# One 66-row float32 product for a head's scores and decay, in a hybrid encoder trunk on Trainium2

## The chip, the cores and the metric

The kernel runs on 1 core of one Trainium2 chip. The metric is device time in microseconds (us). The engines are PE (TensorE, the matrix products), DVE (VectorE), ACT (ScalarE), POOL (GpSimd) and SP (SyncE, which here only issues DMAs). Data lie in on-chip tiles of 128 partitions ("rows" below), matrix products land in 8 PSUM banks of 128 rows and 512 float32 columns.

## The reference

Two layers over 256 tokens of width 1024. Each layer is a normalisation, a mixer with three parallel branches, a second normalisation and a feed-forward part (dense in layer 0, top 2 of 8 experts in layer 1). The branch that the change touches is the forgetting attention, 8 heads of width 64:

```python
log_f = jax.nn.log_sigmoid(f_logit + b_f)
F = jnp.cumsum(log_f, axis=1).transpose(0, 2, 1)
...
s = jnp.einsum('bhqd,bhkd->bhqk', qb, kh) * scale          # scale = 1/8
s = s + (Fqb[..., :, None] - F[..., None, :])
s = jnp.where(k_pos[None, :] <= q_pos[:, None], s, -jnp.inf)
p = jax.nn.softmax(s, axis=-1)
return jnp.einsum('bhqk,bhkd->bhqd', p, vh)
```

So a score of query q and key k is a product over 64 values plus F[q] - F[k], the accumulated log decay of the head. The other branches are a short gated convolution and a chunked gated linear attention (GLA).

## The kernel before

**Weights and panels.** The mixer of a layer (`mixer` in the block of each engine) goes through 23 panels (`panels_of`, line 56): k, q, v, cqk, cv, cr, u, cg, bg, then gates and projections of the branches, then the output. A panel is a product of the 256 tokens' activations with 1024 x 512 (or 512 x 512) weights. The weights arrive in units of 1 MB on SP's queue (6 slots), ACT rounds a unit to a high part (`split_unit`, line 605, the copy in line 613), DVE forms the low part (line 957), both into 3 slots. PE takes three products for each float32 one (`mm3`, lines 1474 to 1476: high by high, high by low, low by high). Consecutive panels take turns in two pairs of PSUM banks; a panel may start when the panel two before has been copied out (`evac_act`, `evac_dve`).

**The order of the work** is written out by hand, for every engine. On PE (end of its `mixer`): panel 0 (k), the narrow product for the decay logits and the GLA's low rank part (`narrow`), panel 1 (q), `decay_logits` (the GLA's), and then, ahead of each panel p from 2 on, `head_scores(p - 3)`, `head_transpose(p - 4)` and `head_values(p - 5)` as far as these heads exist. So one head's scores stand ahead of each of the panels 3 to 10, and the transposes of a head's probabilities stand behind the next head's scores. ACT and DVE do the head's softmax between their weight splits: DVE masks and takes the maximum (`scores`, line 1090), ACT the exponentials (`exps`, line 684), DVE the normalisation (`normalise`, lines 1102 to 1104).

**Queries and keys** are copied out of PSUM by ACT, 128 rows x 1024 columns each, into `kT` (line 637) and `qT` (line 650). Two heads share a column block: the even one lies in rows 0 to 63, the odd one in rows 64 to 127. ACT's copy of the queries stands behind the exponentials of the GLA's decay (lines 645 to 648), which wait for a chain on DVE (lines 1008 to 1016).

**The decay.** DVE makes F as 8 rows of 256 (`f_sum`, line 992), rounds it to a high part, takes the low part and negates both (`f_parts`, lines 993 to 997). POOL sends these rows by eight small DMAs (lines 545 and 546) to `f_query` and `f_key`, in which each head has 4 rows at row 0, 32, 64 or 96: F high, F low, 1, 1 against 1, 1, -F high, -F low. The ones were set once, at the start (lines 533 and 534).

**A head's scores** (`head_scores`) are, for each of the two blocks of 128 queries, a float32 product over 64 rows (line 1577), with 128 key columns for the first block and 256 for the second, and on top of it in the same PSUM bank a product over the 4 decay rows (line 1578):

```python
r, m, g = (h % 2) * DH, h // 2, 32 * (h % 4)
for t, cols in ((0, slice(0, P)), (1, slice(P, 3 * P))):
    pe.matmul(ps[:, bank, cols], qT[r:r + DH, m, q], kT[r:r + DH, m, 0:nk], start=True, stop=False)
    ins = pe.matmul(ps[:, bank, cols], f_query[g:g + 4, h // 4, q], f_key[g:g + 4, h // 4, 0:nk],
                    start=False, stop=True)
```

Of the kernel before, what the change touches and what calls it, by code (L numbers as in the profile page):

```python
# [22 lines left out]
def hybrid_trunk(nc, x, gain, mix_w, small_w, params, b_f, w_a2, dense_gu, dense_w2, router_w, moe_gu, moe_w2, out):  # L23
# [5 lines left out]
    P = 128  # L29
    S, D = x.shape[1], x.shape[2]  # L30
# [55 lines left out]
    with ctx:  # L86
        def sb(name, shape, dt=F32, c=ctx):
            return c.enter_context(nc.sbuf_tensor(name, shape, dt))

        def sem(name):  # L90
            return ctx.enter_context(nc.semaphore(name))
# [46 lines left out]
        mix = ExitStack()  # L138
        qT = sb("qT", [P, 4, S], c=mix)
        kT = sb("kT", [P, 4, S], c=mix)  # L140
        vA = sb("vA", [P, TT, WB], c=mix)
        oa_hi = sb("oa_hi", [P, 4, S], F32R, c=mix)
        oa_lo = sb("oa_lo", [P, 4, S], F32R, c=mix)
        obc_hi = sb("obc_hi", [P, 4, S], F32R, c=mix)
        obc_lo = sb("obc_lo", [P, 4, S], F32R, c=mix)
        probs = sb("probs", [P, 2, 3 * P], c=mix)
        f_query = sb("f_query", [100, 2, S], F32R, c=mix)
        f_key = sb("f_key", [100, 2, S], F32R, c=mix)
        f_sum = merged[0:HA, 4, :]
        f_parts = sb("f_parts", [HA, 4, S], F32R, c=mix)  # L150
        logf = merged[0:HA, 2, :]
# [36 lines left out]

        attC = qT[:, :, :].rearrange("p a t -> p (a t)")
        states = kT[:, 0:3, :].rearrange("p a t -> p (a t)").rearrange("p (n m e) -> p n m e", n=3, m=NPAIR)  # L190
        oC = vA[:, :, :].rearrange("p a t -> p (a t)")
# [56 lines left out]
        x_rows = nc.dram_tensor("x_rows", [NROW + 2 * S, D], F32).ap()  # L248
        y_rows = nc.dram_tensor("y_rows", [YROW + 1, D], F32).ap()


# [21 lines left out]
        s_aTc, s_ln, s_rows, s_fone = sem("s_aTc"), sem("s_ln"), sem("s_rows"), sem("s_fone")  # L273
        s_frow = [sem(f"s_frow{j}") for j in range(2)]
        gain0_loaded = sem("gain0_loaded")
# [199 lines left out]
        def _(pool):  # L475
# [56 lines left out]

            pool.memset(f_query[:, :, :].bitcast(F32), 1.0).then_inc(s_fone, 1)
            pool.memset(f_key[:, :, :].bitcast(F32), 1.0).then_inc(s_fone, 1)
            pool.wait_ge(s_fone, 2)

            for l in range(L):
                if l > 0:
                    inverse_root(2 * l)
                    pool.wait_ge(g_lin, l)  # L540
                pool.dma_start(wa2[:, :], w_a2[l]).then_inc(wa2_loaded, 16)
                pool.wait_ge(s_rows, 3 * (l + 1))
                for j in range(2):
                    for i in range(2):
                        pool.dma_start(f_query[i:97 + i:32, j, :], f_parts[4 * j:4 * j + 4, i, :]).then_inc(s_frow[j], 16)
                        pool.dma_start(f_key[2 + i:99 + i:32, j, :], f_parts[4 * j:4 * j + 4, 2 + i, :]).then_inc(s_frow[j], 16)
                pool.wait_ge(g_ms, l + 1)
                pool.tensor_tensor(ors[:, :], oss[:, :], mhalf[:, 0:2 * HC], ALU.pow).then_inc(g_rstd, 1)
                inverse_root(2 * l + 1)
                if l == 0:  # L550
                    pool.memset(zeros[:, :], 0.0).then_inc(rows_zero, 1)
                    pool.wait_ge(rows_zero, 1)
                    for e in range(NE):
                        pool.dma_start(x_rows[e * CAP:(e + 1) * CAP, :], zeros[:, :]).then_inc(zero_rows, 16)
                    pool.dma_start(y_rows[YROW:YROW + 1, :], zeros[0:1, :]).then_inc(zero_rows, 16)
# [28 lines left out]
        def _(act):  # L584
# [30 lines left out]
            def mixer(l):  # L615
# [19 lines left out]
                if l == 1:  # L635
                    act.wait_ge(zero_rows, 16 * (NE + 1))
                act.copy(kT[:, :, :].rearrange("p a t -> p (a t)"), banks(0 if G0 % 2 == 0 else 2, 2)).then_inc(evac_act, 1)
                split_to(units_until(G0 + 2) + 1)
# [10 lines left out]
                done(1)  # L649
                act.mul(qT[:, :, :].rearrange("p a t -> p (a t)"), banks(2 if G0 % 2 == 0 else 0, 2), DH ** -0.5).then_inc(evac_act, 1)  # L650

# [269 lines left out]
        def _(dve):  # L921
# [38 lines left out]
            def mixer(l, ahead):  # L960
# [19 lines left out]
                ins.then_inc(s_split, 1)  # L980
                split_to(units_until(G0 + 1))

                dve.wait_ge(prm_loaded, 16)
# [8 lines left out]
                link(dve.tensor_tensor_scan(out=f_sum, data0=ones8, data1=logf, initial=0.0, op0=ALU.mult, op1=ALU.add))  # L992
                dve.tensor_copy(f_parts[:, 0, :], f_sum).then_inc(s_rows, 1)
                dve.wait_ge(s_rows, 3 * l + 1)
                dve.tensor_tensor(f_parts[:, 1, :], f_sum, f32(f_parts[:, 0, :]), ALU.subtract).then_inc(s_rows, 1)
                dve.wait_ge(s_rows, 3 * l + 2)
                dve.tensor_scalar(f_parts[:, 2:4, :], f32(f_parts[:, 0:2, :]), -1.0, None, ALU.mult).then_inc(s_rows, 1)
                split_to(units_until(G0 + 2))
# [6 lines left out]
                log_sigmoid_prep(lg[0], lg[1], lg[2]).then_inc(g_neg, 1)  # L1005
                split_to(units_until(G0 + 2) + 1)
                dve.wait_ge(g_ln, l + 1)
                link(dve.tensor_tensor(lg[0], lg[1], lg[2], ALU.subtract))
# [462 lines left out]
        def _(pe):  # L1471
# [25 lines left out]
            def mixer(l):  # L1497
# [5 lines left out]
                def panel(p):  # L1503
# [3 lines left out]
                    if p >= 2:  # L1507
                        who = EVAC[p - 2]
                        pe.wait_ge(evac_act if who == "act" else evac_dve, evacuated(g - 2, who))
                    if name == "proj10":  # L1510
                        pe.wait_ge(b_out, l + 1)
# [50 lines left out]
                def head_scores(h):  # L1562
                    a = l * HA + h
                    if h == 0:
                        pe.wait_ge(s_frow[0], 64 * (l + 1))
                        pe.wait_ge(evac_act, evacuated(G0 + 1, "act"))
                        pe.wait_ge(g_neg, l + 1)
                    if h == 4:
                        pe.wait_ge(s_frow[1], 64 * (l + 1))
                    if h >= 2:  # L1570
                        pe.wait_ge(a_max, a - 1)
                    r, m, g = (h % 2) * DH, h // 2, 32 * (h % 4)
                    bank = BX + h % 2
                    for t, cols in ((0, slice(0, P)), (1, slice(P, 3 * P))):
                        q = slice(t * P, (t + 1) * P)
                        nk = (t + 1) * P
                        pe.matmul(ps[:, bank, cols], qT[r:r + DH, m, q], kT[r:r + DH, m, 0:nk], start=True, stop=False)  # L1577
                        ins = pe.matmul(ps[:, bank, cols], f_query[g:g + 4, h // 4, q], f_key[g:g + 4, h // 4, 0:nk],  # L1578
                                        start=False, stop=True)
                    ins.then_inc(a_score, 1)  # L1580
# [416 lines left out]
```

## Time and profile before

| what | us |
|---|---|
| median of the 3 timed runs | 1553.32 |
| lowest and highest of them | 1553.14, 1556.81 |
| the profiled execution, its own time | 1556.84 |
| its span in the trace | 1555.2 |
| PE busy | 1502.0 |
| DVE busy | 1103.8 |
| ACT busy | 916.1 |
| POOL busy | 68.9 |

All times inside the trace are those of the one profiled execution, counted from the start of its span; its own time is 1.6 us more than the span. A busy time is the sum of an engine's instructions without overlap. Layer 0's mixer fills about 15 to 279 us, its dense part 287 to 479, layer 1's mixer 487 to 753, and the experts the rest.

### The profile page before, as it was taken

The page shows a single profiled execution, that of the slowest core. Times are in us where ns is not written, and L with a number is a line of the kernel's source. Part 1 is how long each engine was busy: PE and PEld are TensorE (multiplying, and loading weights), DVE is VectorE, ACT ScalarE, POOL GpSimd, SP SyncE. Part 2 cuts the span into 40 slices and gives each one's busy share as a digit, 9 for nine tenths or more (in the row PEclk, how much of TensorE's full clock was granted, in tenths as well). Part 3 has the DMA queues.
Part 4 walks back from the last instruction along what each step waited for, and adds up shares of the span by engine and source line. Part 5 has one row for each costly group of instructions (what it writes and reads, how often), then busy time and mean ns, then how long its engine had stood idle before and what let it go on. Part 6 is the DMA issues. An engine that isn't in the chain of part 4 may idle for free.

```text
span 1555.2 us, 22300 instructions
## 1 busy us (share of the span) xinstructions
PE 1502.0 (97%) x8692; PEld 1303.7 (84%) x8692; DVE 1103.8 (71%) x970; ACT 916.1 (59%) x848; POOL 68.9 (4%) x101
## 2 busy tenths in 40 slices
PE   7999999899998999999899999999999999999995
PEld 7889999899998889999778787887878878787884
DVE  5546466444445646565678898888888889888886
ACT  5544444433333653535377777777777777777773
POOL 4000000200000100000010000000000000000200
PEclk9999999899999999999999999999999999999998
DMA  7544343755526444442897998989989899998991
GB/s 319 190 148 150 136 163 126 308 202 179 186 81 244 164 152 146 137 162 66 327 347 308 369 422 340 396 345 379 423 317 413 343 383 383 350 420 345 369 423 64
DMA packets 60733, 417.02 MB, mean 268 GB/s; under 512 B 7248, under 2 KB 7344, under 8 KB 12416
## 3 DMA queue, kind: packets, MB, share of 16 engines
q1 hardware_dynamic: 54864, 397.43, 65.7%
q0 software_dynamic: 5808, 18.73, 3.1%
q8 instruction: 43, 0.70, 0.2%
q14 instruction: 18, 0.15, 0.0%
HBM read 405.06 MB, written 11.01 MB: 268 GB/s over the span
## 4 chain that ended last, share of the span: by engine, by line
PE 95%; DVE 2%; issue 1%; ACT 1%; DMA 1%; POOL 0%; POOLq 0%; DVEq 0%; ACTq 0%
PE ps L1474 30%; PE ps L1476 29%; PE ps L1475 29%; PE ps L1805 1%; PE ps L1577 1%; PE ps L1602 1%; PE ps L1578 1%; DMA merged<-in_gain 1%; DVE hn L940 0%; PE ps L1588 0%; PE ps L1812 0%; POOL rstd L493 0%; DVE xs_lo L1269 0%; DVE w_lo L1241 0%; ACT w_hi L801 0%
## 5 line engine op out<-in xcount | busy, mean ns | idle before, releaser
L1241 DVE TENSOR_TENSOR w_lo<-raw,w_hi 128x2048 fp32r<-128x2048 f32 x261 | 598.2, 2292 | 94.7 <-ACT w_hi L801 88.9
L801 ACT CAST w_hi<-raw 128x2048 fp32r<-128x2048 f32 x260 | 497.9, 1915 | 197.6 <-PE ps L1476 197.6
L1474 PE MATMUL ps<-act_hi,w_hi 128*128 128x256 f32 x1120 | 321.5, 287 | 1.5 <-DVE act_lo L948 1.5
L1475 PE MATMUL ps<-act_lo,w_hi 128*128 128x256 f32 x1120 | 319.1, 285 | 0.0
L1476 PE MATMUL ps<-act_hi,w_lo 128*128 128x256 f32 x1120 | 319.0, 285 | 0.0
L1474 PE MATMUL ps<-w_hi,xs_hi 128*128 128x512 f32 x708 | 284.6, 402 | 11.1 <-DVE xs_lo L1269 8.0
L957 DVE TENSOR_TENSOR w_lo<-raw,w_hi 128x2048 fp32r<-128x2048 f32 x80 | 182.7, 2290 | 145.3 <-ACT w_hi L613 145.2
L1476 PE MATMUL ps<-w_hi,xs_lo 128*128 128x512 f32 x708 | 277.1, 391 | 0.0
L1475 PE MATMUL ps<-w_lo,xs_hi 128*128 128x512 f32 x708 | 276.4, 390 | 0.0
L613 ACT CAST w_hi<-raw 128x2048 fp32r<-128x2048 f32 x80 | 152.3, 1908 | 165.6 <-PE ps L1476 162.8
L1474 PEld LDWEIGHTS ps<-act_hi,w_hi 128*128 128x128 f32 x1120 | 217.1, 194 | 5.3 <-issue 2.6
L1475 PEld LDWEIGHTS ps<-act_lo,w_hi 128*128 128x128 f32 x1120 | 217.3, 194 | 0.4
L1476 PEld LDWEIGHTS ps<-act_hi,w_lo 128*128 128x128 f32 x1120 | 216.9, 194 | 0.0
L1474 PEld LDWEIGHTS ps<-w_hi,xs_hi 128*128 128x128 f32 x708 | 133.2, 188 | 38.4 <-DVE xs_lo L1269 9.7
L1476 PEld LDWEIGHTS ps<-w_hi,xs_lo 128*128 128x128 f32 x708 | 133.0, 188 | 28.7
L1475 PEld LDWEIGHTS ps<-w_lo,xs_hi 128*128 128x128 f32 x708 | 133.4, 188 | 25.4
L1185 DVE TENSOR_TENSOR w_lo<-raw,w_hi 128x2048 fp32r<-128x2048 f32 x32 | 73.3, 2292 | 92.2 <-ACT w_hi L743 92.2
L1474 PE MATMUL ps<-w_hi,eh_hi 128*128 128x512 f32 x348 | 136.9, 394 | 0.0
L1476 PE MATMUL ps<-w_hi,eh_lo 128*128 128x512 f32 x348 | 136.0, 391 | 0.0
L1475 PE MATMUL ps<-w_lo,eh_hi 128*128 128x512 f32 x348 | 135.7, 390 | 0.0
L743 ACT CAST w_hi<-raw 128x2048 fp32r<-128x2048 f32 x32 | 60.9, 1904 | 106.6 <-PE ps L1476 106.6
L1474 PEld LDWEIGHTS ps<-w_hi,eh_hi 128*128 128x128 f32 x348 | 65.4, 188 | 15.5 <-issue 2.2
(312 smaller groups left out, 1697.1 us busy)
## 6 DMA issues: line engine op xcount, KB each, us to landing
raw<-in_moe_gu SPq DMA_DIRECT2D x174, 1024.0 KB, 9.2
raw<-in_moe_w SPq DMA_DIRECT2D x88, 1024.0 KB, 9.0
raw<-in_mix_w SPq DMA_DIRECT2D x80, 1024.0 KB, 4.9
raw<-in_dense_gu SPq DMA_DIRECT2D x22, 1024.0 KB, 4.9
raw<-in_dense_w SPq DMA_DIRECT2D x11, 1024.0 KB, 4.9
x_rows<-zeros POOLq DMA_DIRECT2D x8, 512.0 KB, 9.1
xtok<-x_rows POOLq DMA_DIRECT2D x7, 512.0 KB, 8.1
y_rows<-yrow POOLq DMA_DIRECT2D x7, 512.0 KB, 8.9
```

The lines of the kernel that those rows point to most:

```text
L613: act.copy(w_hi[:, u % SRING, :], raw[:, u % MRING, :]).then_inc(m_hi, 1)
L743: act.copy(w_hi[:, t, :], raw[:, slot, :]).then_inc(d_hi[t], 1)
L801: act.copy(w_hi[:, slot, :], src).then_inc(e_hi[t], 1)
L957: dve.tensor_tensor(w_lo[:, u % SRING, :], raw[:, u % MRING, :], f32(w_hi[:, u % SRING, :]), ALU.subtract).then_inc(m_lo, 1)
L1185: dve.tensor_tensor(w_lo[:, t, :], raw[:, slot, :], f32(w_hi[:, t, :]), ALU.subtract).then_inc(d_lo[t], 1)
L1241: dve.tensor_tensor(w_lo[:, slot, :], raw[:, 3 * t + fs, :] if src is None else src, f32(w_hi[:, slot, :]), ALU.subtract).then_inc(e_lo[t], 1)
L1474: pe.matmul(o, a_hi, b_hi, start=start, stop=False, skip_group_check=True)
L1475: pe.matmul(o, a_hi, b_lo, start=False, stop=False, skip_group_check=True)
L1476: return pe.matmul(o, a_lo, b_hi, start=False, stop=stop, skip_group_check=True)
L1577: pe.matmul(ps[:, bank, cols], qT[r:r + DH, m, q], kT[r:r + DH, m, 0:nk], start=True, stop=False)
L1578: ins = pe.matmul(ps[:, bank, cols], f_query[g:g + 4, h // 4, q], f_key[g:g + 4, h // 4, 0:nk], start=False, stop=True)
L1602: pe.matmul(ps[r:r + DH, BO, 0:S], vA[:, 0, v], probsT[:, 0:S], start=True, stop=False)
```

## The change

The decay becomes two more rows of the score product. `qh` and `kh` replace `qT` and `kT`: each of the 8 heads has a block of 256 columns of its own, its 64 values in rows 0 to 63. Row 64 is F in `qh` and 1 in `kh`, row 65 is 1 in `qh` and -F in `kh`, all in float32. `f_query`, `f_key` and `f_parts` are gone, and `head_scores` has one product over 66 rows where it had two.

ACT copies only the even heads (64 rows, 1024 columns), DVE the odd ones, from PSUM rows 64 to 127 to tile rows 0 to 63; PE waits for them by a new semaphore (`s_odd`) ahead of panels 2 and 3 and ahead of the first head. POOL sets rows 64 and 65 of both tiles to 1 in every layer, since the tiles share memory with others. The decay sums and their negative go to a DRAM tensor (`f_rows`) by two DMAs and, after a wait, back into row 64 of `qh` and row 65 of `kh` by two more, all of POOL's queue.

```diff
-        qT = sb("qT", [P, 4, S], c=mix)
-        kT = sb("kT", [P, 4, S], c=mix)
+        qh = sb("qh", [P, HA, S], c=mix)
...
+        kh = sb("kh", [P, HA, S], c=mix)
...
-        f_query = sb("f_query", [100, 2, S], F32R, c=mix)
-        f_key = sb("f_key", [100, 2, S], F32R, c=mix)
...
-        f_parts = sb("f_parts", [HA, 4, S], F32R, c=mix)
+        f_neg = merged[0:HA, 5, :]
...
+        f_rows = nc.dram_tensor("f_rows", [2, HA * S], F32).ap()
...
# POOL
-            pool.memset(f_query[:, :, :].bitcast(F32), 1.0).then_inc(s_fone, 1)
-            pool.memset(f_key[:, :, :].bitcast(F32), 1.0).then_inc(s_fone, 1)
-            pool.wait_ge(s_fone, 2)
...
             for l in range(L):
                 if l > 0:
                     inverse_root(2 * l)
+                    pool.wait_ge(zero_rows, 16 * (NE + 1))
+                    pool.wait_ge(n_rstd, TT * (2 * l + 1))
+                pool.memset(qh[DH:DH + 2, :, :], 1.0).then_inc(s_fone, 1)
+                pool.wait_ge(s_fone, 2 * l + 1)
+                pool.memset(kh[DH:DH + 2, :, :], 1.0).then_inc(s_fone, 1)
+                if l > 0:
                     pool.wait_ge(g_lin, l)
                 pool.dma_start(wa2[:, :], w_a2[l]).then_inc(wa2_loaded, 16)
-                pool.wait_ge(s_rows, 3 * (l + 1))
-                for j in range(2):
-                    for i in range(2):
-                        pool.dma_start(f_query[i:97 + i:32, j, :], f_parts[4 * j:4 * j + 4, i, :]).then_inc(s_frow[j], 16)
-                        pool.dma_start(f_key[2 + i:99 + i:32, j, :], f_parts[4 * j:4 * j + 4, 2 + i, :]).then_inc(s_frow[j], 16)
+                pool.wait_ge(s_fone, 2 * (l + 1))
+                pool.wait_ge(s_rows, 2 * (l + 1))
+                pool.dma_start(f_rows[0:1, :].rearrange("a (h t) -> (a h) t", t=S), f_sum).then_inc(s_fout, 16)
+                pool.dma_start(f_rows[1:2, :].rearrange("a (h t) -> (a h) t", t=S), f_neg).then_inc(s_fout, 16)
+                pool.wait_ge(s_fout, 32 * (l + 1))
+                pool.dma_start(qh[DH:DH + 1, :, :].rearrange("p h t -> p (h t)"), f_rows[0:1, :]).then_inc(s_frow, 16)
+                pool.dma_start(kh[DH + 1:DH + 2, :, :].rearrange("p h t -> p (h t)"), f_rows[1:2, :]).then_inc(s_frow, 16)
...
# ACT
-                act.copy(kT[:, :, :].rearrange("p a t -> p (a t)"), banks(0 if G0 % 2 == 0 else 2, 2)).then_inc(evac_act, 1)
+                act.copy(kh[0:DH, 0::2, :], banks(0 if G0 % 2 == 0 else 2, 2)[0:DH, :].rearrange(
+                    "p (a t) -> p a t", t=S)).then_inc(evac_act, 1)
...
-                act.mul(qT[:, :, :].rearrange("p a t -> p (a t)"), banks(2 if G0 % 2 == 0 else 0, 2), DH ** -0.5).then_inc(evac_act, 1)
+                act.mul(qh[0:DH, 0::2, :], banks(2 if G0 % 2 == 0 else 0, 2)[0:DH, :].rearrange(
+                    "p (a t) -> p a t", t=S), DH ** -0.5).then_inc(evac_act, 1)
...
# DVE
                 split_to(units_until(G0 + 1))
+                dve.wait_ge(m_used, units_until(G0))
...
+                dve.tensor_copy(kh[0:DH, 1::2, :], banks(0 if G0 % 2 == 0 else 2, 2)[DH:P, :].rearrange(
+                    "p (a t) -> p a t", t=S)).then_inc(s_odd, 1)
...
-                dve.tensor_copy(f_parts[:, 0, :], f_sum).then_inc(s_rows, 1)
-                dve.wait_ge(s_rows, 3 * l + 1)
-                dve.tensor_tensor(f_parts[:, 1, :], f_sum, f32(f_parts[:, 0, :]), ALU.subtract).then_inc(s_rows, 1)
-                dve.wait_ge(s_rows, 3 * l + 2)
-                dve.tensor_scalar(f_parts[:, 2:4, :], f32(f_parts[:, 0:2, :]), -1.0, None, ALU.mult).then_inc(s_rows, 1)
+                dve.sem_inc(s_rows, 1)
+                dve.tensor_scalar(f_neg, f_sum, -1.0, None, ALU.mult).then_inc(s_rows, 1)
...
                 split_to(units_until(G0 + 2) + 1)
+                dve.wait_ge(m_used, units_until(G0 + 1))
+                dve.tensor_scalar(qh[0:DH, 1::2, :], banks(2 if G0 % 2 == 0 else 0, 2)[DH:P, :].rearrange(
+                    "p (a t) -> p a t", t=S), DH ** -0.5, None, ALU.mult).then_inc(s_odd, 1)
                 dve.wait_ge(g_ln, l + 1)
...
# PE
+                        if p < 4:
+                            pe.wait_ge(s_odd, 2 * l + p - 1)
...
-                        pe.wait_ge(s_frow[0], 64 * (l + 1))
+                        pe.wait_ge(s_frow, 32 * (l + 1))
...
+                        pe.wait_ge(s_odd, 2 * (l + 1))
...
-                        pe.matmul(ps[:, bank, cols], qT[r:r + DH, m, q], kT[r:r + DH, m, 0:nk], start=True, stop=False)
-                        ins = pe.matmul(ps[:, bank, cols], f_query[g:g + 4, h // 4, q], f_key[g:g + 4, h // 4, 0:nk],
-                                        start=False, stop=True)
+                        ins = pe.matmul(ps[:, bank, cols], qh[0:DH + 2, h, q], kh[0:DH + 2, h, 0:nk], start=True, stop=True)
```

## Rows read from the trace of the kernel before

**Rows 1.** Page, part 1: busy time, share of the span, instructions of each engine.
```profile
PE 1502.0 (97%) x8692; PEld 1303.7 (84%) x8692; DVE 1103.8 (71%) x970; ACT 916.1 (59%) x848; POOL 68.9 (4%) x101
```

**Rows 2.** Layer 0's heads: length; busy PE, PEld, DVE, ACT, POOL; clock; DMA share.
```profile
53.20:162.00 108.80, 108.80 (x727) 94.84 (x725) 60.68 (x103) 53.60 (x73) 0.00 (x0) 1.00 0.45 155
```

**Rows 3.** Timeline of PE, second head of layer 0: start us, duration us, engine, line.
```profile
66.69 0.28 PE L1476 MATMUL ps<-act_hi,w_lo 128*128 128x256 f32 x1
66.90 0.48 PE L1577 MATMUL ps<-kT,qT 64*128 64x128 f32 x2
67.32 0.32 PE L1578 MATMUL ps<-f_key,f_query 4*128 4x128 f32 x1
67.57 0.70 PE L1577 MATMUL ps<-kT,qT 64*128 64x256 f32 x2
68.19 0.38 PE L1578 MATMUL ps<-f_key,f_query 4*128 4x256 f32 x1
68.50 0.55 PE L1588 MATMUL ps<-ident,probs 128*128 128x128 f32 x3
```

**Rows 4.** Timeline of PE, transposes behind a panel without scores.
```profile
160.73 0.28 PE L1476 MATMUL ps<-obc_hi,w_lo 128*128 128x256 f32 x1
160.85 0.49 PE L1588 MATMUL ps<-ident,probs 128*128 128x128 f32 x3
```

**Rows 5.** Timeline of PE, a head's values: full-height products with 64 stationary columns.
```profile
81.98 0.65 PE L1602 MATMUL ps<-raw,vA 128*64 128x256 f32 x2
82.46 0.38 PE L1603 MATMUL ps<-raw,vA 128*64 128x128 f32 x2
```

**Rows 6.** Timeline of PE, eight full-height float32 products of 128 columns (GLA).
```profile
195.19 1.95 PE L1647 MATMUL ps<-raw,qT 128*128 128x128 f32 x16
197.06 0.44 PE L1655 MATMUL ps<-kT,raw 64*64 64x128 f32 x4
```

**Rows 7.** Timelines of DVE: waits in layer 0, and a 1024-column operation from PSUM.
```profile
30.09 0.47 DVE L988 TENSOR_SCALAR merged<-ps,bf 8x256 f32<-8x256 f32 x1 [4.11 <-PE ps L1476]
...
44.70 2.28 DVE L957 TENSOR_TENSOR w_lo<-raw,w_hi 128x2048 fp32r<-128x2048 f32 x1
47.42 0.69 DVE L1008 TENSOR_TENSOR hn<-hn 128x512 f32<-128x512 f32 x1 [0.44 <-ACT hn L641]
...
610.72 1.22 DVE L1048 TENSOR_TENSOR raw<-raw,ps 128x1024 f32<-128x1024 f32 x1 [0.47 <-PE ps L1476]
```

**Rows 8.** Timeline of ACT: its copy of the queries in layer 0.
```profile
51.94 1.00 ACT L650 ACTIVATE qT<-ps 128x1024 f32<-128x1024 f32 x1
```

**Rows 9.** Timeline of PE: the last products ahead of the first head.
```profile
53.05 0.39 PE L1475 MATMUL ps<-w_lo,act_hi 128*128 128x512 f32 x1
53.27 0.39 PE L1476 MATMUL ps<-w_hi,act_lo 128*128 128x512 f32 x1
```

**Rows 10.** Timelines of POOL: the first decay DMA, and a memset of 1024 columns.
```profile
36.17 0.60 POOL L545 DMA_DIRECT2D f_query<-f_parts  x1 [16.79 <-DVE f_parts L997]
...
283.22 0.95 POOL L551 MEMSET zeros<- 128x1024 f32 x1
```

**Rows 11.** View of tile f_key: its eight DMAs from issue to landing.
```profile
DMA to landing us min/median/max: 1.6/3.4/4.8
```

**Rows 12.** DMA view: count, KB each, median us from issue to landing.
```profile
y_rows<-zeros POOLq DMA_DIRECT2D x1, 4.0 KB, 20.1
```

**Rows 13.** Timeline, last head of layer 1: end of its normalisation, start of its transposes.
```profile
631.39 0.35 DVE L1104 TENSOR_SCALAR probs<-probs,rs 128x256 f32<-128x256 f32 x1
...
633.86 0.27 PE L1588 MATMUL ps<-ident,probs 128*128 128x128 f32 x1
```

**Rows 14.** Stretch of layer 1's first normalisation (columns as in rows 2).
```profile
479.00:487.00 8.00, 3.56 (x18) 2.73 (x18) 4.91 (x7) 4.53 (x7) 2.60 (x3) 0.79 0.62 257
```

**Rows 15.** Groups of PE's stationary loads: busy us, mean ns, idle before.
```profile
L1475 PEld LDWEIGHTS ps<-act_lo,w_hi 128*128 128x128 f32 x1120 | 217.3, 194 | 0.4
...
L1577 PEld LDWEIGHTS ps<-kT,qT 64*128 64x128 f32 x64 | 9.4, 185 | 4.6 <-issue 2.1
```

More of the change, by code:

```diff
@@ L187, in hybrid_trunk @@
         assert at[0] <= 3 * UN
-        attC = qT[:, :, :].rearrange("p a t -> p (a t)")
-        states = kT[:, 0:3, :].rearrange("p a t -> p (a t)").rearrange("p (n m e) -> p n m e", n=3, m=NPAIR)
+        attC = qh[:, 0:4, :].rearrange("p a t -> p (a t)")
+        states = kh[:, 0:3, :].rearrange("p a t -> p (a t)").rearrange("p (n m e) -> p n m e", n=3, m=NPAIR)
         oC = vA[:, :, :].rearrange("p a t -> p (a t)")
@@ L273, in hybrid_trunk @@
         s_aTc, s_ln, s_rows, s_fone = sem("s_aTc"), sem("s_ln"), sem("s_rows"), sem("s_fone")
-        s_frow = [sem(f"s_frow{j}") for j in range(2)]
+        s_fout, s_frow, s_odd = sem("s_fout"), sem("s_frow"), sem("s_odd")
         gain0_loaded = sem("gain0_loaded")
@@ L981, in mixer @@
                 split_to(units_until(G0 + 1))
+                dve.wait_ge(m_used, units_until(G0))
+                if l == 1:
+                    dve.wait_ge(zero_rows, 16 * (NE + 1))
+                dve.tensor_copy(kh[0:DH, 1::2, :], banks(0 if G0 % 2 == 0 else 2, 2)[DH:P, :].rearrange(
+                    "p (a t) -> p a t", t=S)).then_inc(s_odd, 1)
                 dve.wait_ge(prm_loaded, 16)
@@ L1564, in head_scores @@
                     if h == 0:
-                        pe.wait_ge(s_frow[0], 64 * (l + 1))
+                        pe.wait_ge(s_frow, 32 * (l + 1))
                         pe.wait_ge(evac_act, evacuated(G0 + 1, "act"))
+                        pe.wait_ge(s_odd, 2 * (l + 1))
                         pe.wait_ge(g_neg, l + 1)
-                    if h == 4:
-                        pe.wait_ge(s_frow[1], 64 * (l + 1))
                     if h >= 2:
                         pe.wait_ge(a_max, a - 1)
-                    r, m, g = (h % 2) * DH, h // 2, 32 * (h % 4)
                     bank = BX + h % 2
```

## The prediction, made before the change was run

> **What bounds the kernel now.** I read the busy shares of the page first: TensorE is busy for 1502.0 us of the 1555.2 us span [rows 1]. That is a whole-kernel average, so the next view is the table of stretches over the two stages that hold the attention heads. In the first of them (53.2 to 162 us) TensorE is busy for 108.80 of 108.80 us at a granted clock of 1.00, VectorE for 60.68, ScalarE for 53.60, and the DMA engines for 0.45 [rows 2]; the second, layer 1's (526.3 to 636), reads alike. So in both stages the time is the sum of TensorE's steps, and a step that is removed there is worth its full length as long as no other engine comes last.
>
> The third view is the order of instructions on TensorE around one head [rows 3]. The reader should look at start times, since durations overlap. The last product of the panel starts at 66.69, the head's four score operations at 66.90, 67.32, 67.57 and 68.19, the following transposes at 68.50. From 66.69 to 68.50 are 1.81 us. Where a panel is followed by transposes without scores between, the same distance is 0.12 (160.73 to 160.85, [rows 4]). **A head's scores thus cost 1.81 - 0.12 = 1.69 us.** There are 8 heads in each of 2 layers: 16 x 1.69 = 27.0 us, all of it in stages where TensorE never rests.
>
> Why so much: a float32 product runs as two passes. In full-height form (128 rows) 256 columns take 82.46 - 81.98 = 0.48 us from start to start [rows 5], and eight products of 128 columns take 197.06 - 195.19 = 1.87, 0.23 each [rows 6]. The score products have 64 rows and take 0.42 (128 columns) and 0.62 (256), the decay products have 4 rows and take 0.25 and 0.31 [rows 3]. Each of the four holds some 0.15 to 0.2 us more than its columns ask for, and before the first there are 0.21 instead of 0.12. The height changes at every one of them: 128, 64, 4, 64, 4, 128 rows. I read the surplus as the price of changing the height: the next stationary operand isn't loaded while the product before still runs.
>
> **The change part by part.**
>
> *The decay products go (16 x 2).* Their steps are 0.25 + 0.31 = 0.56 us a head [rows 3], 9.0 us in all, on the path.
>
> *The score products get 66 rows.* No row of before shows a product of 66 rows. One bound is the 64-row price, 0.42 + 0.62 with the 0.09 before them: then only the 9.0 us are gained. The other is the full-height price [rows 5, 6]: 0.22 to 0.23 for 128 columns, 0.45 to 0.48 for 256 (the 0.48 holds a change to 64 stationary columns), no 0.09 ahead: 0.67 to 0.71 a head. I take 0.70, since 66 rows don't fit in the lower half and the neighbours on both sides are full-height products, so no height changes at all. The gain is 1.69 - 0.70 = 0.99 a head, 15.8 us over 16. The Trainium skill, TensorEngine Tiling, Available Configurations and Key Properties, lists heights of 128, 64 and 32 rows and says that changing the mode drains the engine; 66 rows would be in the 128 mode, and by that page the sum would be the 15.8.
>
> *The odd heads are copied by VectorE (2 operations a layer).* One of 128x1024 out of PSUM takes 1.22 us [rows 7], and I take that for 64x1024. ScalarE's copies keep their 1024 columns and so their length. The copy of the keys falls in the 4.11 us in which VectorE waits for the narrow product anyway [rows 7], and costs nothing; the cover is 2.9 us wider than needed. The three f_parts operations become one, 0.5 us less of VectorE, before weight splits that wait for ScalarE: nothing. **The copy of the queries has less cover.** It stands between the split at 44.70 and the operation at 47.42, which had waited 0.44 for ScalarE [rows 7]. It puts some 1.15 us in a hole of 0.44, so the decay chain of the linear attention is late by 0.7, with ScalarE's exponentials behind it, and ScalarE's own query copy, 51.94 to 52.94 [rows 8], ends at about 53.65. TensorE would want it at 53.27 + 0.22 (the spacing of 53.05 and 53.27) = 53.5 [rows 9]. That is a new stall of 0.15 to 0.25 us once a layer; **-0.4 us in all** is charged. Behind it ScalarE's and VectorE's splits and the copy of v shift by the same 0.7, and the head's softmax with them, which has a panel of 12 us to end in.
>
> *The decay rows go through DRAM.* Eight small DMAs on POOL's queue a layer become two writes, a wait, and two reads. The first issue, now at 36.17 [rows 10], can come a little earlier, about 35.5, since two VectorE operations are gone ahead of it. Two issues of 0.6 (to 36.7), a landing of x, two issues (1.2), a landing of y: the rows are there by 37.9 + x + y at most. Small transfers of this kind landed in 1.6 to 4.8 us [rows 11]; with 4.8 twice it is 47.5, and TensorE asks at 53.27 + 0.12 = 53.4. 5.9 us of cover are left; cost nothing. If the cover were gone, each further us would stall TensorE in both layers.
>
> *POOL's memsets.* Two of 2x2048 now stand ahead of the small weight's DMA in every layer. A memset of 1024 columns took 0.95 us [rows 10], so 1.9 each, 3.8 together against 1.0 in layer 0 before. POOL then waits 16.79 us for the decay sums [rows 10], in layer 1 longer still; hidden. The weight that they delay is asked for only after the second panel.
>
> *The softmax has less room.* The transposes of a head follow the next head's scores, so they are asked for 1 us earlier. The tightest I found is the last head of layer 1: its normalisation ends at 631.39 + 0.35 = 631.74 and the transposes start at 633.86 [rows 13]. Of 2.1 us some 1.1 are left. Nothing is charged. *New waits on TensorE* for the odd copies of the keys come a panel (12 us) after the copy.
>
> **The sum:** -9.0 (decay products) - 6.8 (height changes around the scores) + 0.4 (query copy) = **-15.4 us**. The profiled execution took 1556.84 us, so it would be 1541.4; the three timed runs have their median at 1553.32, 3.5 below it, and against that the same sum gives 1537.9. The runs span 3.7 us. TensorE's granted clock is a mean 0.79 around layer 1's normalisation [rows 14], that is, it is at the 1.2 GHz level for part of it after the engine's rest, and where such a stretch ends differs; I add 1.5 us to each end of the range for that.
>
> **The rivals.**
>
> (1) *Only the decay products' own steps are gained*: a 66-row product keeps the price of a 64-row one, because a partial height isn't loaded ahead. For it: every product of less than 128 rows in rows 3 shows the surplus. Against it: both passes of one product, which share a height, show none. 9.0 - 0.4 = 8.6 gained, 1544.7 us.
>
> (2) *Loads aren't hidden within one set of rows.* Then each of the four passes waits for its own load, 0.18 us [rows 15]: 0.67 + 4 x 0.18 = 1.39 a head, 0.30 gained x 16 = 4.8, less 0.4 is 4.4: 1548.9 us, within 0.3%. Against it: the full-height panels show products each 0.12 apart with a load of 0.19 for each [rows 4, 15], so loads there are hidden. The Trainium skill, TensorE: Matmul & The Clock Gate, What overlaps and what doesn't, states it so: a load overlaps running products only where the row group differs. This case's trace disagrees where full-height products follow each other.
>
> (3) *Slower: the decay rows arrive too late.* Place: the first head's wait on TensorE in each layer. From 37.9 + x + y = 53.4 on, x + y of 15.5, it stalls; it eats the whole gain at (15.4 / 2) more, 23.2, and gives slower by over 0.3% at 25.6. For it: a 4 KB transfer of POOL's queue took 20.1 us to land [rows 12], though behind eight of 512 KB, and weights of 1 MB are streaming at the time. Against it: those landed in under 5 us beside the same stream. At 20.1 twice the stall is 24.7 a layer: 49.4 - 15.4 = +34.0, 1587.3 us.
>
> (4) *The change doesn't do what it says*: the 66 rows are built as a 64-row and a 2-row product, which is the sequence of now. Then only the query copy counts: +0.4, 1553.7 us. Nothing in the source asks for it.
>
> **How the numbers follow.** Chances: forecast 0.77, (1) 0.14, (2) 0.04, (3) 0.03, (4) 0.02. About 0.3% (4.7 us) is what a measurement of this kernel can tell from no change. Faster: forecast and (1), 0.91; same: (2) and (4), 0.06; slower: (3), 0.03. The predicted time is the forecast's, 1537.9. Its own range takes the gain from 15.0 to 16.3 and the 1.5 of the clock, 1535.5 to 1540. To hold 8 in 10 and something for misjudged prices it reaches to (1): low 1535.0, high 1545.0.
>
> **What the changed profile would show.** Right: score products "66*128", 32 fewer small ones; from a panel's last product to the transposes some 0.8 us instead of 1.81, the three after each other at 0.12, then about 0.22 and 0.45; TensorE at 100% in the head stages; VectorE's 64x1024 copies of some 1.2 us, one in the wait ahead of the narrow result, the other ahead of the chain, and a short stall of TensorE at the first head put down to ScalarE. (1) would show 0.42 and 0.62 as before, (2) equal gaps before every pass, (3) an idle TensorE at about 53 us released by a DMA. The forecast would be wrong, too, if the softmax came last at the transposes, which would show as stalls released by VectorE's normalisation.

## The result and the profile after

The changed kernel takes 1535.43 us in the median of its 4 runs (1534.21 to 1537.2), the kernel before 1553.98 in 4 runs: ratio 0.9876, 95% interval 0.9859 to 0.9892, some 19 us gained. The forecast was 15.4 us, with a range from 8.3 to 18.3 below the shown median of 1553.32; the interval of the ratio, 17 to 22 us, lies around its favourable end. The measured gain, 1553.98 - 1535.43 = 18.55 us, is just outside that range, larger than the forecast by 3.2. (The time itself is 0.4 us inside the low end of 1535.0, which was counted from a median 0.7 us lower.) The direction and the removal of the steps around the scores came as predicted, the amount did not. Over the runs of this study up to and with the first padding experiments the means are 1554.15 us (52 runs of before) and 1535.56 (12 runs of the changed kernel), 18.6 apart with a standard error of 0.4. With 27 more runs of before, taken with the last experiments, its mean is 1554.02, and the two are 18.5 apart.

The page's first lines after the change:

```profile
span 1532.9 us, 22236 instructions
...
PE 1480.1 (97%) x8660; PEld 1292.1 (84%) x8660; DVE 1108.1 (72%) x970; ACT 916.1 (60%) x848; POOL 70.1 (5%) x95
```

The view of the new score line: first and last start, then the forms.

```profile
L1587 PE MATMUL ps<-kh,qh x64: 272/363/382, 53.3 to 605.7; 66*128 66x128 f32 x32, 66*128 66x256 f32 x32
```

The order on TensorE around the second head of layer 0, against [rows 3] (the four passes of the two products are merged into one line):

```profile
65.43 0.28 PE L1486 MATMUL ps<-act_hi,w_lo 128*128 128x256 f32 x1
65.55 0.82 PE L1587 MATMUL ps<-kh,qh 66*128 66x128 f32 x4
66.20 0.49 PE L1596 MATMUL ps<-ident,probs 128*128 128x128 f32 x3
66.45 0.47 PE L1484 MATMUL ps<-w_hi,act_hi 128*128 128x512 f32 x1
```

From the panel's last product to the transposes are now 66.20 - 65.43 = 0.77 us, where there were 1.81. The first score product starts 0.12 behind the panel, as the transposes did in [rows 4], and the four passes take 0.65. The three transposes got shorter, too: 66.45 - 66.20 = 0.25 where 68.50 to 68.81 were 0.31.

The first head of layer 0, against [rows 9]:

```profile
52.81 0.39 PE L1486 MATMUL ps<-w_hi,act_lo 128*128 128x512 f32 x1
53.30 0.89 PE L1587 MATMUL ps<-kh,qh 66*128 66x128 f32 x4
53.84 0.47 PE L1484 MATMUL ps<-act_hi,w_hi 128*128 128x256 f32 x1
54.15 0.28 PE L1485 MATMUL ps<-act_lo,w_hi 128*128 128x256 f32 x1
```

Here 0.49 lie between panel and head instead of 0.23, the stall of the query copy. VectorE and ScalarE show where it comes from (against [rows 7, 8]; timelines, layer 0):

```profile
26.72 1.23 DVE L990 COPY kh<-ps 64x1024 f32<-64x1024 f32 x1 [0.40 <-PE ps L1486]
...
46.55 1.23 DVE L1015 TENSOR_SCALAR qh<-ps 64x1024 f32<-64x1024 f32 x1
47.70 0.68 DVE L1018 TENSOR_TENSOR hn<-hn 128x512 f32<-128x512 f32 x1
```
```profile
52.20 1.00 ACT L654 ACTIVATE qh<-ps 64x1024 f32<-64x1024 f32 x1
```

ScalarE's copy ends at 53.20, and TensorE starts at 53.30. The other two paths, POOL's timeline (against [rows 10]) and the last head of layer 1 (against [rows 13]):

```profile
17.70 1.81 POOL L537 MEMSET qh<- 2x2048 f32 x1
19.57 1.80 POOL L539 MEMSET kh<- 2x2048 f32 x1
...
35.19 0.53 POOL L545 DMA_DIRECT2D f_rows<-merged  x1 [13.35 <-DVE merged L1004]
...
38.09 0.50 POOL L549 DMA_DIRECT2D kh<-f_rows  x1
```
```profile
611.52 0.35 DVE L1114 TENSOR_SCALAR probs<-probs,rs 128x256 f32<-128x256 f32 x1
...
612.89 0.27 PE L1596 MATMUL ps<-ident,probs 128*128 128x128 f32 x1
```

The last read of the decay rows is issued at 38.09 and lands 3.8 us later, 11 us before the first head; the softmax keeps 1.0 us.

**Where the 22.4 us between the two profiled executions lie.** The table gives the time between starts of the same products of TensorE (in us; a head stage reaches from the last panel product ahead of the first head to the first one behind the eighth). "Again" is another execution of the kernel before. The stages that are left out agree within 0.03.

| stage | before | again | after | padded in both layers |
|---|---|---|---|---|
| first panel to first head, layer 0 | 38.35 | 37.88 | 37.88 | 38.35 |
| head stage, layer 0 | 101.76 | 101.78 | 93.38 | 101.86 |
| dense part, first step | 25.15 | 24.53 | 22.98 | 25.13 |
| first panel to first head, layer 1 | 39.45 | 37.88 | 37.89 | 39.43 |
| head stage, layer 1 | 101.75 | 101.76 | 93.38 | 101.86 |
| experts | 781.38 | 781.81 | 780.59 | 781.33 |

The head stages give 8.38 + 8.37 = 16.75. The other four rows hold the same work, apart from the copies and the decay rows off TensorE, and 0.47 + 2.17 + 1.56 + 0.79 = 5.0 us between them; 0.6 more lie behind the last product. The clock column shows why. This is the dense part's first step and layer 1 up to its first head (length; busy PE, PEld, DVE, ACT, POOL; clock; DMA share), before and after:

```profile
287.50:312.90 25.40, 25.36 (x193) 25.26 (x193) 11.96 (x9) 9.80 (x7) 2.28 (x5) 0.90 1.02 391
486.90:526.60 39.70, 39.70 (x268) 37.02 (x268) 24.12 (x31) 22.97 (x24) 4.51 (x8) 0.96 0.46 160
```
```profile
278.70:301.90 23.20, 23.20 (x193) 23.07 (x194) 11.89 (x9) 9.80 (x7) 2.20 (x5) 1.00 1.02 397
475.80:514.20 38.40, 38.28 (x269) 35.55 (x269) 25.71 (x31) 22.53 (x24) 2.76 (x6) 1.00 0.47 166
```

Both stages follow a rest of TensorE (a normalisation). Before, a part of each runs at the 1.2 GHz level (mean 0.90 and 0.96), after the change none.

### The profile page after: what moved, and what is told of

Same layout as the page of the kernel before. It is cut to its first block, busy times and chain, and to the rows that moved or that the text cites. A ratio compares the mean times of both kernels' runs of the same rounds, so it can differ in the third digit from the quotient of the medians.

```text
span 1532.9 us, 22236 instructions
## 1 busy us (share of the span) xinstructions
PE 1480.1 (97%) x8660; PEld 1292.1 (84%) x8660; DVE 1108.1 (72%) x970; ACT 916.1 (60%) x848; POOL 70.1 (5%) x95
## 4 chain that ended last, share of the span: by engine, by line
PE 95%; DVE 3%; issue 1%; ACT 1%; DMA 1%; POOL 0%; POOLq 0%; DVEq 0%; ACTq 0%
PE ps L1484 30%; PE ps L1486 30%; PE ps L1485 30%; PE ps L1813 1%; PE ps L1587 1%; PE ps L1610 1%; DMA merged<-in_gain 1%; DVE hn L945 0%; DVE w_lo L1251 0%; PE ps L1820 0%; PE ps L1596 0%; DVE xs_lo L1279 0%; DVE act_lo L953 0%; ACT w_hi L806 0%; PE ps L1829 0%
```

## The experiments

**The kernel before, against itself.**

> The kernel before, against itself. Two theories for the 3 to 4 us by which the gain exceeds the forecast. Clock theory: how long TensorE stays at the 1.2 GHz level after its three rests differs from run to run of one and the same kernel; then the runs here spread over 2 to 4 us, time and mean granted clock fall on one line, and the ratio is 1.000 within 0.15%. Mechanism theory: the runs of one kernel agree within 0.5 us at one clock.

1553.93 us median in 11 runs (1553.15 to 1556.9), ratio 0.9998 (0.9989 to 1.0007). The profiled run, 1554.39 us, has the head stages of before within 0.02 and other values in the rows after the rests (table). So one kernel spreads over 4 us, and the trace puts this spread where the clock is low. Times and clocks go together, though not on one line: of the runs of before, the eight at a mean granted clock of 0.989 took 1556.4 to 1557.1 us, the six at 0.993 took 1552.6 to 1553.6. The clock theory holds for the spread.

**The changed kernel again**, twice.

> The changed kernel again. At equal mean granted clock the difference to before should be what TensorE's steps say: 16 heads at 1.09 us each less two stalls of 0.33, 16.8 us (17.0 to 17.5 if the steps outside the heads gained too). The rest of the 22.5 us between the two profiled executions (5.5) should go with the clock: ratio 0.9885 to 0.9892. If the whole difference belongs to the change, the ratio is 0.9860 at equal clock.

> The changed kernel once more, for the yardstick: 8 runs so far lay at 1534.15 to 1537.2, mean 1535.3. Luck theory: the mean of more runs moves towards 1537.4 (16.8 under the mean of before's 37 runs, 1554.2). Place theory: it stays at 1535.3 within 0.5.

1534.76 (ratio 0.9877, 0.9861 to 0.9893) and 1536.18 (0.9889, 0.9874 to 0.9904). The head stages are 93.36 or 93.37 in each trace. The ratio is below what was expected from the steps and a clock that evens out (0.9885 to 0.9892) the first time and inside that range the second; the means, 1535.0 and 1536.1, neither stay put nor reach 1537.4. This left open whether the rest of the gain is luck.

**The score product over 64 rows.** This leaves the decay out of the scores.

```diff
-ins = pe.matmul(ps[:, bank, cols], qh[0:DH + 2, h, q], kh[0:DH + 2, h, 0:nk], start=True, stop=True)
+ins = pe.matmul(ps[:, bank, cols], qh[0:DH, h, q], kh[0:DH, h, 0:nk], start=True, stop=True)
```

> The changed kernel with the score product over rows 0 to 63 alone (the decay is left out of the scores). Height-change theory: a change on the way in and one on the way out, none between the two products: from the panel's last product to the transposes 0.21 + 0.22 + 0.62 = 1.05 us instead of 0.78, +0.27 a head, +4 us in all against the changed kernel. Partial-height theory (a product of 64 rows or less is never loaded ahead): 0.21 + 0.42 + 0.62 = 1.25, +7.5 us. Neither: 0.78, no difference, and 66 rows are nothing special.

1542.82 us, ratio 0.992 (0.9903 to 0.9937). Two rows fewer cost 7 us in the mean. TensorE's timeline:

```profile
65.66 0.28 PE L1486 MATMUL ps<-act_hi,w_lo 128*128 128x256 f32 x1
65.87 0.92 PE L1587 MATMUL ps<-kh,qh 64*128 64x128 f32 x4
66.72 0.55 PE L1596 MATMUL ps<-ident,probs 128*128 128x128 f32 x3
```

66.72 - 65.66 = 1.06 us, the 1.05 of the height-change theory; partial height by itself would have shown 1.25. The time alone would have spoken for the partial-height theory (+7.5). But the head stages are 95.87, 2.5 us longer each, and that is 5.0 of the 7. The other 2 are left to the stages behind rests: in the trace the dense part's first step takes 25.70 instead of 22.98 and layer 1 up to its first head 39.76 instead of 37.89.

The single passes show where a change is paid. In the kernel before, the two passes of a 64-row product of 128 columns start 0.22 us apart:

```profile
66.90 0.37 PE L1577 MATMUL ps<-kT,qT 64*128 64x128 f32 x1
...
67.12 0.27 PE L1577 MATMUL ps<-kT,qT 64*128 64x128 f32 x1
```

At full height two such passes are 0.11 apart (0.23 for a product, [rows 6]). In the 64-row kernel the second product's first pass starts 66.20 - 65.87 = 0.33 us behind the first product's:

```profile
66.20 0.38 PE L1587 MATMUL ps<-kh,qh 64*128 64x256 f32 x1
```

That is one long distance of 0.22 and one of 0.11. So the price of a change sits partly ahead of the first pass behind it and partly after that pass, and a second 64-row product without a change pays none.

**The 66 rows split into 64 and 2**, the same result with the two products of before.

```diff
-ins = pe.matmul(ps[:, bank, cols], qh[0:DH + 2, h, q], kh[0:DH + 2, h, 0:nk], start=True, stop=True)
+pe.matmul(ps[:, bank, cols], qh[0:DH, h, q], kh[0:DH, h, 0:nk], start=True, stop=False)
+ins = pe.matmul(ps[:, bank, cols], qh[DH:DH + 2, h, q], kh[DH:DH + 2, h, 0:nk], start=False, stop=True)
```

> The changed kernel with each 66-row product split into one over rows 0 to 63 and one over rows 64 and 65, the same result. Height-change theory: five changes again, and two passes in the small product too: 0.21 + 0.42 + 0.42 + 0.62 + 0.62 = 2.3 us from panel to transposes, +1.5 a head, +24 us. If only the number of products and their columns counted: +0.66 a head, +10.5 us.

**Every 66-row product twice**: the same diff with rows 0 to 65 in both products, so that scores and decay count double.

> The changed kernel with every 66-row product done twice into the same bank (the scores and the decay are doubled): as many products and columns as the 64 + 2 split, without a change of height. Height-change theory: +0.66 a head, +10.5 us against the changed kernel, and some 13 us below the split. If a second product in the same bank or a partial height costs by itself: as slow as the split.

The split: 1562.21 us, ratio 1.0051 (1.0034 to 1.0067), slower than before. Twice 66 rows: 1546.86, ratio 0.9951 (0.9935 to 0.9968). Both have as many products, passes and columns. Split first, then twice 66 rows:

```profile
66.87 0.28 PE L1486 MATMUL ps<-act_hi,w_lo 128*128 128x256 f32 x1
67.08 0.49 PE L1587 MATMUL ps<-kh,qh 64*128 64x128 f32 x2
67.49 0.48 PE L1588 MATMUL ps<-kh,qh 2*128 2x128 f32 x2
67.91 0.70 PE L1587 MATMUL ps<-kh,qh 64*128 64x256 f32 x2
68.53 0.69 PE L1588 MATMUL ps<-kh,qh 2*128 2x256 f32 x2
69.16 0.55 PE L1597 MATMUL ps<-ident,probs 128*128 128x128 f32 x3
```
```profile
66.07 0.28 PE L1486 MATMUL ps<-act_hi,w_lo 128*128 128x256 f32 x1
66.19 0.39 PE L1587 MATMUL ps<-kh,qh 66*128 66x128 f32 x2
66.41 0.39 PE L1588 MATMUL ps<-kh,qh 66*128 66x128 f32 x2
66.64 0.60 PE L1587 MATMUL ps<-kh,qh 66*128 66x256 f32 x2
67.07 0.59 PE L1588 MATMUL ps<-kh,qh 66*128 66x256 f32 x2
67.50 0.49 PE L1597 MATMUL ps<-ident,probs 128*128 128x128 f32 x3
```

The reader should compare the distances: 0.41, 0.42, 0.62, 0.63 against 0.22, 0.23, 0.43, 0.43. From panel to transposes they make 2.29 us against 1.43. The head stages are 105.7 and 98.6 us, so (105.7 - 98.6) / 8 = 0.89 us a head is the price of five changes of height, 0.18 for one. A second product in the same bank costs the full-height steps of its columns and nothing more.

**ScalarE's copy of the queries ahead of its wait for the decay chain.**

```diff
+                done(1)
+                act.mul(qh[0:DH, 0::2, :], ..., DH ** -0.5).then_inc(evac_act, 1)
                 act.wait_ge(g_cum, 2 * (l + 1))
...
-                done(1)
-                act.mul(qh[0:DH, 0::2, :], ..., DH ** -0.5).then_inc(evac_act, 1)
```

> The changed kernel with ScalarE's copy of the queries ahead of its wait for the decay chain, where it rests for 2.3 us. If the stall ahead of the first head comes from that copy, the first score product starts 0.23 us after the panel's last one instead of 0.48, once a layer: -0.5 us in all, up to -0.9 if the slow first products behind it go as well. If the stall has another cause, the gap stays 0.48.

> The early query copy once more: 0.33 us less in each head stage by the trace. 1534.9 us mean, 0.6 below the changed kernel's 1535.6; more than 1 us either way would be the clock again.

1535.07 and 1535.8 us (ratios 0.9879, 0.9863 to 0.9896, and 0.9887, 0.9872 to 0.9903), mean of the 8 runs 1535.17. The trace is plain: the head follows the panel at once, and each head stage is 93.05, 0.33 us shorter.

```profile
52.75 0.40 PE L1486 MATMUL ps<-w_hi,act_lo 128*128 128x512 f32 x1
52.98 0.82 PE L1587 MATMUL ps<-kh,qh 66*128 66x128 f32 x4
```

The runs can't tell it from the changed kernel (0.4 us below its mean, about the standard error). It is the best version here by its steps.

**The kernel before without its decay products.** This too leaves the decay out of the scores.

```diff
-pe.matmul(ps[:, bank, cols], qT[r:r + DH, m, q], kT[r:r + DH, m, 0:nk], start=True, stop=False)
-ins = pe.matmul(ps[:, bank, cols], f_query[...], f_key[...], start=False, stop=True)
+ins = pe.matmul(ps[:, bank, cols], qT[r:r + DH, m, q], kT[r:r + DH, m, 0:nk], start=True, stop=True)
```

> The kernel before without its decay products (the decay is left out of the scores). Height-change theory: 0.21 + 0.22 + 0.62 = 1.05 us from panel to transposes instead of 1.81, -0.76 a head, -12 us against before, although the two products removed have only 0.56 us of steps. Partial-height theory: exactly their steps go, -0.56 a head, -9.0 us.

1543.46 us, ratio 0.9931 (0.9914 to 0.9947), 10.4 us. The time alone lies between both theories, the trace doesn't:

```profile
66.33 0.28 PE L1476 MATMUL ps<-act_hi,w_lo 128*128 128x256 f32 x1
66.54 0.92 PE L1577 MATMUL ps<-kT,qT 64*128 64x128 f32 x4
67.39 0.55 PE L1586 MATMUL ps<-ident,probs 128*128 128x128 f32 x3
```

The four score passes start 0.21 behind the panel, the transposes 1.06 behind it, 0.75 less than before. The head stages are 95.75, 12.0 us less for both layers. What is missing in the time is where this trace shows the low clock again: layer 0 up to its first head took 38.62 and the dense part's first step 24.96, where the shortest seen are 37.87 and 22.98.

**The score product over all 128 rows.**

```diff
+pool.memset(qh[DH:P, :, :], 0.0)
 pool.memset(qh[DH:DH + 2, :, :], 1.0)
...
+pool.memset(kh[DH:P, :, :], 0.0)
 pool.memset(kh[DH:DH + 2, :, :], 1.0)
...
-ins = pe.matmul(ps[:, bank, cols], qh[0:DH + 2, h, q], kh[0:DH + 2, h, 0:nk], start=True, stop=True)
+ins = pe.matmul(ps[:, bank, cols], qh[0:P, h, q], kh[0:P, h, 0:nk], start=True, stop=True)
```

> The changed kernel with the score product over all 128 rows, rows 66 to 127 zero in both tiles, the same result. Both theories: no difference, 0.78 us from panel to transposes; a number of rows above 64 costs nothing. If 66 rows are cheaper or dearer than full height, the steps of 0.66 us differ. Two longer memsets on POOL stand in waits.

1535.97 us, ratio 0.9885 (0.9867 to 0.9903); head stages 93.35 and 93.34. TensorE's timeline has the distances of the changed kernel, 0.12 and 0.65:

```profile
65.88 0.28 PE L1490 MATMUL ps<-act_hi,w_lo 128*128 128x256 f32 x1
66.00 0.82 PE L1591 MATMUL ps<-kh,qh 128*128 128x128 f32 x4
66.65 0.49 PE L1600 MATMUL ps<-ident,probs 128*128 128x128 f32 x3
```

66 rows and 128 rows cost the same.

**Padding.** The rest of the gain was still open, so the changed kernel was made as long as the one before, with the same 66-row product repeated. The repeats add up in PSUM, so these kernels compute other scores.

```diff
-ins = pe.matmul(ps[:, bank, cols], qh[0:DH + 2, h, q], kh[0:DH + 2, h, 0:nk], start=True, stop=True)
+more = (2 if t == (0 if h == 0 else 1) else 1) if True else 0
+for i in range(more + 1):
+    ins = pe.matmul(ps[:, bank, cols], qh[0:DH + 2, h, q], kh[0:DH + 2, h, 0:nk], start=i == 0,
+                    stop=i == more)
```

This is the padding in both layers. In one layer alone the condition is `l == 0` or `l == 1`, and for 17 us in one layer the counts are 4 and 2.

> The changed kernel with 66-row products repeated (seven heads of a layer get 0.22 + 0.43 + 0.43 us more, one 0.22 + 0.22 + 0.43; the scores come out as multiples), so that each head stage is as long as before, +8.4 us a layer. The clock's low stretches outside the head stages cost 3.2 us on average in the kernel before and 1.1 in the changed one, counted above the shortest stages seen. If that follows from where TensorE's rests lie, which the stage lengths set, this kernel behaves as the one before: 1553.8 us median, none under 1552.5, ratio 1.000. If the runs of the changed kernel were only lucky or the change itself saves more than its steps: +16.9 on 1534.8 to 1535.3, 1551.7 to 1552.2 us, ratio 0.9985 to 0.999.

> The same padding in layer 0 alone, +8.4 us ahead of the first of the three rests; the distances between the rests stay those of the changed kernel. If the distances between the rests set the clock's loss: +8.4 on 1535.1, 1543.5 us. If the distance from the start matters too: up to 2 us more.

> The same padding in layer 1 alone, +8.4 us between the second rest and the third. If the distance between these two rests is what the change moved to a better place: 8.4 + 2 on 1535.1, 1545.5 us. If not: 1543.5.

Behind the last rest, the padding is `keep_warm(110)` in place of `keep_warm(6)` ahead of the experts, 104 more small products that leave the result as it is.

> The changed kernel with 104 more of the small bfloat16 products that keep TensorE busy ahead of the experts, about 17 us, all behind the third rest. Place theory: the stages around the rests stay as in the changed kernel, so the time is 1535.6 plus the padding as the trace has it (1552.5 if it is 16.9), below the 1554.2 of the kernel padded in both layers. Chance theory: both are alike once the padding's length is taken off.

> The padding of both layers put into layer 0, +17.0 us ahead of the first rest. Place theory with distances between rests: they are those of the changed kernel, so 1552.5 us mean. If the distance from the start matters: another value, up to 3 us more. Chance theory: 1552.5 plus or minus 0.6.

> The padding of both layers put into layer 1, +17.0 us between the second and the third rest. Place theory: another value than the padding in layer 0, up to 3 us. Chance theory: 1552.5 plus or minus 0.6 as well.

The padding's length is taken from the trace (head stages 101.86 and 110.33 instead of 93.37; experts 796.9 instead of 780.5) and taken off the mean of the runs:

| kernel | runs | ratio to before, interval | mean us | padding | mean without it, standard error |
|---|---|---|---|---|---|
| changed | 12 | | 1535.56 | 0 | 1535.6, 0.4 |
| 16.4 us behind the last rest | 11 | 0.9989 (0.998 to 0.9998) | 1551.94 | 16.4 | 1535.5, 0.3 |
| 17 us in layer 1 | 11 | 0.9991 (0.9982 to 1.0) | 1552.32 | 17.0 | 1535.3, 0.3 |
| 17 us in layer 0 | 11 | 0.9997 (0.9988 to 1.0006) | 1553.16 | 17.0 | 1536.2, 0.5 |
| 8.5 us in layer 0 | 5 | 0.9934 (0.992 to 0.9947) | 1543.95 | 8.5 | 1535.5, 0.3 |
| 8.5 us in layer 1 | 5 | 0.9939 (0.9925 to 0.9952) | 1544.63 | 8.5 | 1536.1, 0.8 |
| 8.5 us in each layer | 11 | 1.0 (0.9991 to 1.0009) | 1554.20 | 17.0 | 1537.2, 0.4 |
| before, less the 16.8 of its head stages | 52 | | 1554.15 | 16.8 | 1537.4, 0.2 |

The last two rows agree, and so do the first two. (With the 27 later runs of before the last row is 1537.2.) Padded in both layers to the stage lengths of before, the changed kernel is as slow as the one before, and none of its runs is under 1552.5, as was expected of it if the stage lengths set the clock's loss. Its lowest run less the padding is 1535.8, and so is that of the kernel before in all its 79 runs; each of the other padded kernels has runs at 1534.0 to 1535.0, like the changed kernel's 1533.9. With 16.4 us behind the last rest it keeps the whole gain: 1.7 us between these two, with a standard error of 0.5. They ran in different rounds, and counted against the kernel before of the same round 1.5 us are left, with a standard error of 0.6.

The granted clock goes the same way. Its mean over a kernel's runs is 0.9912 for the kernel before and 0.9913 for the one padded in both layers, against 0.9924 for the changed kernel and 0.9927 to 0.9929 for the three with 16 to 17 us behind the last rest, in layer 0 or in layer 1 (standard errors of 0.0005 or less; the kernels with 8.5 us in one layer, of five runs each, have 0.9930 and 0.9912). So the 1.5 to 1.8 us beyond the steps belong to where the added time lies and to the clock, hardly to chance and not to a cost inside the changed steps.

Why this placement loses isn't settled. 17 us in layer 1 alone move nothing, 17 in layer 0 alone perhaps 0.6; a loss of up to 3 us had been expected of one of the two. The kernels with 8.5 us in one layer had too few runs to tell (standard errors of 0.3 and 0.8). Single traces don't decide it either. The one of the kernel padded in both layers has the long stages of before (table above), but another execution of before took 37.88 in layer 1 up to its first head, the kernel with 17 us in layer 1 took 39.41 there, and the one padded behind the last rest took 24.33 in the dense part's first step where the changed kernel took 22.98. Only the means over many runs carry this result, and it is shown for the even split over both layers, not as a rule of distances.

## Why the prediction was right, and where it was wrong

- **What bounds it** held: in the head stages TensorE still never rests for another engine but at the first head, and each removed step came off the time.
- **The surplus as the price of changing the height** held, and three pairs of kernels show it: 64 rows against 66 (+0.29 us from panel to transposes), the split against twice 66 rows (+0.86), and before without its decay products (-0.75 for steps of 0.56). The Trainium skill (TensorEngine Tiling, Key Properties) says that changing the tiling mode drains the engine. The traces agree as far as start times can show it: with the five changes of the split the products start late by 0.86 us in sum. Two readings of rows 3 were off. The last of the four products holds 0.31 - 0.23 = 0.08 us more than its columns, not 0.15 to 0.2. And the argument against (1), that both passes of one product show no surplus, doesn't hold: in the kernel before they are 0.22 apart where full height has 0.11.
- **The term of the head was mis-sized.** Forecast 0.99 us a head. Measured: 1.04 up to the transposes (0.65 for the four passes, 0.02 under the low bound, where 0.70 was taken), and 0.05 more in the transposes and the product behind them, which had followed a change of height. With 8.38 a stage and the stall, (8.38 + 0.33) / 8 = 1.09. That is 1.6 us for 16 heads.
- **The stall** was charged with 0.4 us and is 0.66: 0.26 ahead of each layer's first head, where 0.15 to 0.25 was worked out, and 0.07 in that head's first pass: its four passes last 0.89 where those of the early copy last 0.82.
- **The clock step is the one that failed.** The prediction took the stretches at 1.2 GHz for something that only blurs the time, the same for both kernels, and gave it 1.5 us on either side. It isn't the same for both. The steps account for 16.75 of the 18.5 to 18.6 us between the means, the forecast's 15.4 with the head's 1.6 more and the stall's 0.3 more against it; 1.7 to 1.8 are left over. The padding puts 1.5 to 1.7 of that down to where the added time lies, and the runs' granted clocks agree. The range had room for the head or for the clock, not for both. Its inner part was added up loosely as well: 0.67 to 0.71 us a head and a stall of 0.3 to 0.5 give gains of 15.2 to 16.0 us, not 15.0 to 16.3.
- **Rivals.** (1), the 64-row price for 66 rows, is refuted: the four passes take 0.65 us, where 64 rows take 0.85 in the same place. (2), loads not hidden within a set of rows, would add 4 x 0.18 us to them, and is refuted by the same 0.65. (3): the decay rows' last read landed at 41.9 and TensorE asked at 53, so nothing waited. (4): the products are built as "66*128"; as two products the kernel is slower than before, not equal, because the small one takes two passes as well.
- **Covers**: the key copy sits in VectorE's wait, the memsets took 1.8 us each (1.9 expected), the softmax keeps 1.0 us (1.1 expected).

## What to carry to other kernels

Count what happens between products on TensorE, by start times, before trusting the number of columns: a small product of another height costs its neighbours more than itself, and rows added to a product that then joins its neighbours' height cost nothing here. When a kernel rests TensorE a few times, a change ahead of a rest can move a microsecond or two of low clock, and doesn't always. Compare stages with the same instructions first, and where one or two us matter pad a kernel back to its old stage lengths and compare means of ten runs or more, not single traces. A forecast's range needs that share on top of the bounds of its steps, not inside them.

## What the runs showed of the hardware

A float32 product over 66 rows costs what one over 128 does: 0.65 us for 128 and 256 columns together, and head stages of 93.38 against 93.35 us. 64 rows of the same tiles cost 0.31 us a head more ((95.87 - 93.38) / 8), because the height then changes twice. One change of height is worth 0.15 to 0.18 us here. Not expected was that the low clock has a mean that one padding reproduces: the changed kernel padded in both layers averages 1554.20 us in 11 runs (standard error 0.4) and the kernel before 1554.0 to 1554.2, at a mean granted clock of 0.9913 and 0.9912, although single runs of one kernel differ by 4 us. The same length of padding in one layer alone doesn't reproduce it.
